# Block 2's last attention: queries in three parts, compressed steps and output rows between heads, branches by four heads in turn

## The chip, the cores and the metric

The kernel runs on one core of a Trainium2 chip. The metric is the device time of one launch in microseconds (us), median of three runs. Five engines work side by side from their own queues and meet at semaphores: PE (TensorE, matmuls), DVE (VectorE), ACT (ScalarE), POOL (GpSimd) and SP (SyncE, which issues the weight loads).

## What is computed

Two transformer stacks run one behind the other on 256 tokens of width 1024. Block 1 has two layers (three kinds of heads, a gated FFN, a per-layer gate). Block 2 has a convolution layer and then the layer that matters here:

```python
z = rmsnorm(x) @ b_w_in                       # 768 query columns, 36 gate columns, 256 memory-query columns
kv = rmsnorm(x, kv_norm) @ w_kv_shared        # six parts of two groups of 64
kc = rmsnorm(compress(kv[0])); vc = compress(kv[1])   # 15 compressed rows: gelu(flat @ w1) @ w2
# for each of 12 heads, three branches with gates g0, g1, g2:
y = g0 * softmax(q @ kc + bias, masked) @ vc  # compressed
y += g1 * softmax(q @ ks + bias) @ vs         # selected; every block is selected at this length
y += g2 * softmax(q @ kw + bias) @ vw         # window; wider than the sequence
y_mem = softmax(qm @ mem_k) @ mem_v           # 4 heads, no mask
x = x + concat(y, y_mem) @ w_out              # then the last FFN: x + relu(rms(x) @ up)^2 @ down
```

`q`, `kc`, `ks`, `kw` and `qm` are normalised by head (a sum of squares over 64 columns, then a power of -1/2).

## The kernel before, in words

Every weight product is made in three matmuls on numbers split in two parts: `w_hi` and `x_hi` are rounded copies, `w_lo` and `x_lo` what is left. A weight arrives as a **piece** of up to 128x2048 in one of three `raw` buffers; ACT rounds it (L731), DVE takes the difference (L1228), and PE uses it out of one of three slots. `split_upto` on both engines states, at points written out by hand in their queues, up to which piece they have split; `used(stage, i)` splits what piece i of a stage has made room for.

All queues are hand-ordered. In the stage of this change (block 2, second layer) each engine does the following:

- PE runs `wide_product` for `kv` (chunks of 512 and 256 columns) and for `b_in` (chunks of 512, 512 and 36 columns), each chunk 16 steps (8 row blocks, 2 token halves) of three matmuls (`by_tokens`, L2062 to L2064). Chunks alternate between banks 4, 5 and 6, 7, and ACT and DVE empty one half each (`wide_evac`, L983 and L1318).
- Then the keys are doubled, squared and summed (L1888, L1891), POOL makes the factors (`head_rsqrt`, L665), DVE scales them (L1901), and `units(kv_units())` transposes them on PE (L2119). One pass over all queries does the same for the 16 query heads (L1910 to L1915, L1940).
- The compressed rows follow: `flat` (L1927), its two parts, 96 matmuls (L2760 to L2762), Gelu (L1180), transposes (L2769), copies (L1949), 8 matmuls (L2777), a norm over the compressed keys (L1955 to L1961), the block-diagonal values `vdiag` (L1966, L1969), the query transposes, then scores (L2792), softmax (L1984 to L1992), transposes (L2799), values (L2810) and `outputs`.
- `attention(nsa_jobs(0) + nsa_jobs(1))` then runs 24 heads, 12 of the selected branch and then 12 of the window branch, and `attention(mem_jobs(1))` the four memory heads. A head is: scores on PE (L2300), bias and maximum on DVE (L1379; L1376 without bias), Exp on ACT (L1004), transposes on PE (L2310), a copy on DVE (L1391), values on PE (L2328 to L2330). Scores, transposes and outputs have two banks each. Behind every fourth head `outputs` scales four heads and adds them to `xs` (L1338 to L1354).
- At the end `to_T` transposes all of `xs` (L2089), ACT and DVE split it (L923, `rest_T`), and `tall_product` multiplies by the four pieces of `w_out`; `residual` (L1267, L1252) follows, and the last FFN.

Block 1 has a loop `heads(l)` of another kind: scores, transposes and outputs have one bank each, and `out_rows` puts four (or two) **units** of the following product between the scores and the transposes of a head. A unit is three matmuls of 128x256 (`by_weights`, L2070 to L2072).

Of the kernel before, what the change touches and what calls it, by code (L numbers as in the profile page):

```python
# [94 lines left out]
def plan():  # L95
# [29 lines left out]
    for l in range(DEPTH):  # L125
        if l == 0:
            add(("a_in", l), wide("a_w_in_2", 0, A_IN))
        else:
            add(("kv", l), wide("w_kv_shared_2", 0, 6 * NSA_G * HD))
            add(("b_in", l), wide("b_w_in_2", 0, B_IN))  # L130
            for which in range(2):
                add(("cmp", which), [sub("cmp_w1_2", which, k0, KD, (0, CMP_HID)) for k0 in (0, KD)])
        add(("w_out", l), tall("w_out_2", l, KD))
# [30 lines left out]
def place(use, k):  # L164

    if use[0] == "o":
        k = 2 * W_O.index(k // 2) + k % 2
    return (KD * USES.index(use) + k) % XR
# [85 lines left out]
def bass_two_blocks(nc, weights, x_in, p_in, cols_in, consts_in, onehot_in, tables_in, final_in, mem_in,  # L254
                    w2_in, out):
    ctx = ExitStack()
    with ctx:
# [48 lines left out]
        def carver(region, size):  # L306
# [99 lines left out]
        vdiag = cmpT.rearrange("p b s -> p (b s)")[:, 0:NSA_H * HD].rearrange("p (a d) -> p a d", a=NSA_H)  # L406
        flat = xflat[:, 0:2 * 480].rearrange("p (w l g c) -> p w l g c", w=2, l=16, g=NSA_G)
# [21 lines left out]
            tok_a tok_d iq_a blk_done dkk_ready dk_t dk_a rt_d lss_mm lss_in cat_t cat_a cat_d sb_r mk_ready""".split()  # L429
# [47 lines left out]
        def query_units():  # L477
            return (plain(z1, 0, 6, q8[:, 0:6, :], COLS[("b_q_gain_2", 0)])
                    + plain(z1, NSA_H * HD + 3 * NSA_H, 2, q8[:, 6:8, :], COLS[("mem_q_gain_2", 1)]))
# [26 lines left out]
        NJ = MLA_H + DSA_H  # L506

# [112 lines left out]
        def _(pool):  # L620
# [39 lines left out]
            def head_rsqrt(m):  # L660

                n["hn"] += 1
                pool.wait_ge(E["hn_sq"], n["hn"])
                link(nc.gpsimd.tensor_scalar(hms[:, 0:m], hss[:, 0:m], 1.0 / HD, EPS, ALU.mult, ALU.add))
                nc.gpsimd.tensor_tensor(hrs[:, 0:m], hms[:, 0:m], expo[:, 0:m], ALU.pow).then_inc(E["hn_r"], 1)  # L665
# [37 lines left out]
            head_rsqrt(DEPTH * NT * MEM_H)  # L703
            factors(NORM["mix", 0])
            head_rsqrt(NT * MEM_H)
# [3 lines left out]
            head_rsqrt(2 * NT * NSA_G)  # L709
            head_rsqrt(NT * (NSA_H + MEM_H))  # L710
            head_rsqrt(NSA_G)
# [4 lines left out]
        def _(act):  # L716
# [415 lines left out]

            wide_evac(("mem_kv", 0), 2 * MEM_W, mkv[0], mrs)
# [11 lines left out]
            for l in range(DEPTH):  # L1145
                if l == 0:
# [7 lines left out]
                    attention(mem_jobs(0))  # L1154
                else:
                    for d in range(2):
                        rounded(("mix", 1), ("mix", 1), d)

                    def passed():

                        for d in range(2, KD):
                            act.wait_ge(E["x_free"], d - 1)
                            rounded(("mix", 1), ("mix", 1), d)

                    wide_evac(("kv", 1), 6 * NSA_G * HD, kv, ("mix", 1), passed)
                    ahead(ACT.Sigmoid)
                    wide_evac(("b_in", 1), B_IN, z1, ("mix", 1))
                    act.wait_ge(E["wide_a"], n["wide"])
                    act.wait_ge(E["wide_d"], n["wide"])
                    nc.scalar.activation(gate[:, :, :], z1[:, :, NSA_H * HD:NSA_H * HD + 3 * NSA_H], ACT.Sigmoid  # L1170
                                         ).then_inc(E["gat_done"], 1)
                    ahead(ACT.Gelu_apprx_tanh)
                    evac_units(kv_units())
                    act.wait_ge(E["flat_ready"], 1)
                    for w in range(2):
                        nc.scalar.activation(flatR[0][w], flat[:, w].rearrange("p l g c -> p (l g c)"), ACT.Copy
                                             ).then_inc(E["fhi"], 1)
                    for w in range(2):
                        act.wait_ge(E["piece_used"], FIRST[("cmp", w)] + 2)
# [32 lines left out]
        def _(dve):  # L1212
# [604 lines left out]
            for l in range(DEPTH):  # L1817
# [55 lines left out]
                else:  # L1873
                    for d in range(2):
                        rest(GAIN["mix", 1], ("mix", 1), d)
# [993 lines left out]
```

## Time and profile before

| | us |
|---|---|
| median of 3 runs | 1569.39 (1568.0 to 1572.04) |
| the profiled execution | 1570.65, its span 1568.9 |
| PE busy | 1445.7 (92% of the span) |
| DVE busy | 899.4 (57%) |
| ACT busy | 679.7 (43%) |
| POOL busy | 172.5 (11%) |
| mean granted clock of PE | 0.945 of 2.4 GHz |

All stretches are in us from the start of the span. The stage of the change runs from about 1162 to about 1379; what is behind it is the last FFN.

### The profile page before, as it was taken

What the parts mean: (1) busy time and instruction counts of PE and PEld (TensorE: products, weight loads), DVE (VectorE), ACT (ScalarE), POOL (GpSimd) and SP (SyncE); (2) the same over time, 40 slices, a digit from 0 to 9 for tenths busy, and PEclk for the clock granted to TensorE, in tenths of its full rate; (3) what the DMA queues carried; (4) which work ended last, traced back from release to release, by engine and by line L of the source; (5) the groups of instructions that cost most, each with busy time, mean ns of one, the idle gap of its engine ahead of it and who ended that gap; (6) DMA issues with size and microseconds to landing.
All of it is one profiled execution on the core that took longest, in us unless ns stands there. A gap on an engine that the chain in (4) does not pass through costs nothing.

```text
span 1568.9 us, 24443 instructions
## 1 busy us (share of the span) xinstructions
PE 1445.7 (92%) x10298; PEld 1357.7 (87%) x10298; DVE 899.4 (57%) x1224; ACT 679.7 (43%) x961; POOL 172.5 (11%) x146
## 2 busy tenths in 40 slices
PE   7998999999899899999999869899997578899998
PEld 6997999999799799999976759899986467889997
DVE  5576654556647665555666554545565657365554
ACT  5534544334454454344555423434454324254442
POOL 2002100001200220000122001110030100010000
PEclk9999999999899999999999959999998679799999
DMA  8621365555543137765443603454555110045652
GB/s 229 187 99 59 114 206 188 173 179 164 137 142 107 55 108 231 224 197 185 152 141 115 223 17 108 137 203 172 184 180 172 65 52 1 29 160 180 196 179 90
DMA packets 159656, 225.09 MB, mean 143 GB/s; under 512 B 20105, under 2 KB 126601, under 8 KB 159548
## 3 DMA queue, kind: packets, MB, share of 16 engines
q1 hardware_dynamic: 159548, 223.55, 44.1%
q8 instruction: 81, 1.33, 0.4%
q14 instruction: 27, 0.22, 0.0%
HBM read 222.44 MB, written 1.09 MB: 142 GB/s over the span
## 4 chain that ended last, share of the span: by engine, by line
PE 81%; DVE 11%; issue 4%; ACT 3%; POOL 1%; DMA 0%; DVEq 0%; SPq 0%; ACTq 0%; POOLq 0%
PE ps L2070 16%; PE ps L2072 16%; PE ps L2071 16%; PE ps L2062 5%; PE ps L2064 4%; PE ps L2063 4%; PE ps L2349 2%; DVE xT L1252 2%; DVE w_lo L1228 2%; PE ps L2350 2%; PE ps L2351 2%; ACT w_hi L731 1%; PE ps L2300 1%; PE ps L2310 1%; DVE h L1267 1%
## 5 line engine op out<-in xcount | busy, mean ns | idle before, releaser
L1228 DVE TENSOR_TENSOR w_lo<-raw,w_hi 128x2048 fp32r<-128x2048 f32 (+4 forms) x209 | 478.2, 2294 | 301.9 <-ACT w_hi L731 299.5
L2070 PE MATMUL ps<-xT,w_hi 128*128 128x256 f32 x1600 | 462.1, 289 | 9.5 <-DVE w_lo L1228 8.6
L731 ACT ACTIVATE w_hi<-raw 128x2048 fp32r<-128x2048 f32 (+4 forms) x209 | 392.1, 1880 | 178.4 <-PE ps L2072 92.7
L2071 PE MATMUL ps<-xT,w_hi 128*128 128x256 f32 x1600 | 457.0, 286 | 0.0
L2072 PE MATMUL ps<-xT,w_lo 128*128 128x256 f32 x1600 | 456.9, 286 | 0.0
L2070 PEld LDWEIGHTS ps<-xT,w_hi 128*128 128x128 f32 x1600 | 311.7, 195 | 12.6 <-DVE w_lo L1228 9.4
L2071 PEld LDWEIGHTS ps<-xT,w_hi 128*128 128x128 f32 x1600 | 311.7, 195 | 0.5
L2072 PEld LDWEIGHTS ps<-xT,w_lo 128*128 128x128 f32 x1600 | 311.3, 195 | 0.0
L2070 PE MATMUL ps<-hT,w_hi 128*128 128x256 f32 x640 | 182.7, 285 | 5.4 <-DVE hT L1714 4.6
L2071 PE MATMUL ps<-hT,w_hi 128*128 128x256 f32 x640 | 182.2, 285 | 0.0
L2072 PE MATMUL ps<-hT,w_lo 128*128 128x256 f32 x640 | 182.1, 285 | 0.0
L2070 PEld LDWEIGHTS ps<-hT,w_hi 128*128 128x128 f32 x640 | 124.0, 194 | 6.3 <-issue 4.9
L2071 PEld LDWEIGHTS ps<-hT,w_hi 128*128 128x128 f32 x640 | 124.0, 194 | 0.0
L2072 PEld LDWEIGHTS ps<-hT,w_lo 128*128 128x128 f32 x640 | 123.9, 194 | 0.0
L674 POOL TENSOR_TENSOR work<-work,PTb 128x512 f32<-128x512 f32 x38 | 50.9, 1339 | 460.6 <-ACT work L1034 310.1
L2062 PE MATMUL ps<-w_hi,xT 128*128 128x512 f32 (+3 forms) x224 | 88.3, 394 | 12.9 <-DVE w_lo L1228 5.6
L1711 DVE TENSOR_TENSOR work<-work,ps 128x512 f32<-128x512 f32 x54 | 37.1, 687 | 94.3 <-POOL work L674 58.2
L2349 PE MATMUL ps<-xT,w_hi 128*128 128x256 f32 (+1 forms) x288 | 86.3, 300 | 4.4 <-DVE w_lo L1228 4.4
L1044 ACT ACTIVATE hT<-work 128x512 fp32r<-128x512 f32 x54 | 34.1, 632 | 126.5 <-DVE work L1711 126.5
L2064 PE MATMUL ps<-w_hi,xT 128*128 128x512 f32 (+3 forms) x224 | 85.7, 383 | 0.0
L2063 PE MATMUL ps<-w_lo,xT 128*128 128x512 f32 (+3 forms) x224 | 85.6, 382 | 0.0
L2351 PE MATMUL ps<-xT,w_lo 128*128 128x256 f32 (+1 forms) x288 | 83.5, 290 | 0.0
(311 smaller groups left out, 2067.4 us busy)
## 6 DMA issues: line engine op xcount, KB each, us to landing
raw<-in_w_up_dram SPq DMA_DIRECT2D x54, 1024.0 KB, 5.4
raw<-in_w_down_dram SPq DMA_DIRECT2D x54, 1024.0 KB, 5.0
raw<-in_w_gate_dram SPq DMA_DIRECT2D x22, 1024.0 KB, 5.3
raw<-in_w_in_dram SPq DMA_DIRECT2D x14, 1024.0 KB, 5.3
raw<-in_a_w_in_dram SPq DMA_DIRECT2D x10, 1024.0 KB, 5.2
raw<-in_w_o_dram SPq DMA_DIRECT2D x8, 1024.0 KB, 5.0
raw<-in_w_ple_gate_dram SPq DMA_DIRECT2D x8, 1024.0 KB, 5.0
raw<-in_w_out_dram SPq DMA_DIRECT2D x8, 1024.0 KB, 5.0
```

Source lines behind the costliest of these rows:

```text
L674: nc.gpsimd.tensor_tensor(g, g, spread.unsqueeze(1).broadcast_to([P, 2, S]), ALU.mult).then_inc(E["ff_r"], 1)
L731: nc.scalar.activation(w_hi[:, p % RH, 0:piece_width(p)], raw[:, p % RR, 0:piece_width(p)], ACT.Copy).then_inc(E["hi_ready"], 1)
L1228: nc.vector.tensor_tensor(w_lo[:, p % RH, 0:w], raw[:, p % RR, 0:w], w_hi[:, p % RH, 0:w].bitcast(F32), ALU.subtract).then_inc(E["lo_ready ...
L1711: nc.vector.tensor_tensor(hid[:, b, :], gact[:, b, :], PS[2 * b + per_up - 1][:, :], ALU.mult).then_inc(E["ff_hid"], 1)
L2062: nc.tensor.matmul(out_, x(0, k)[:, tok], w[0][:, kk, c0:c1], start=start, stop=False)
L2063: nc.tensor.matmul(out_, x(0, k)[:, tok], w[1][:, kk, c0:c1], start=False, stop=False)
L2064: return nc.tensor.matmul(out_, x(1, k)[:, tok], w[0][:, kk, c0:c1], start=False, stop=stop)
L2070: nc.tensor.matmul(out_, w[0][:, kk, c], x(0, k), start=start and j == 0, stop=False, skip_group_check=True)
L2071: nc.tensor.matmul(out_, w[0][:, kk, c], x(1, k), start=False, stop=False, skip_group_check=True)
L2072: return nc.tensor.matmul(out_, w[1][:, kk, c], x(0, k), start=False, stop=stop, skip_group_check=True)
L2349: nc.tensor.matmul(out_, hi, x(0, k), start=k == 0 and j == 0, stop=False, skip_group_check=True)
L2351: i = nc.tensor.matmul(out_, lo, x(0, k), start=False, stop=k == KD - 1, skip_group_check=True)
```

## The change

The product `b_in` becomes three: `memq` (256 columns), `q 0` (512) and `q 1` (292 columns, the gates among them), each with its own squares (now on ACT), sums, factors and scaling. The key transposes stand inside `q 0`, the memory-query transposes behind `q 1`, the others between the two halves of the compressed rows' 96 matmuls. POOL takes `flat`, the zeroing and `vdiag`; ACT takes the copies of L1895 and L1949. The memory heads come first, and the 24 others follow as four of the selected branch, the same four of the window branch, and so on. The remaining compressed steps stand between heads, and the loop takes the form of `heads(l)`: one bank for scores (0), transposes (2) and outputs (3), with 48 of the 64 units of the output product beside the last 14 heads. `w_out`'s pieces come in the order 3, 0, 1, 2.

```diff
+            add(("memq", l), [sub("b_w_in_2", 0, 0, KD, (B_IN - MEM_W, MEM_W))])
+            for c, c0, w in ((0, 0, 512), (1, 512, B_IN - MEM_W - 512)):
+                add(("q", c), [sub("b_w_in_2", 0, k0, 4, (c0, w)) for k0 in (0, 4)])
...
+            sel, win = nsa_jobs(0), nsa_jobs(1)
+            return mem_jobs(1) + [job for a in range(0, NSA_H, 4) for branch in (sel, win) for job in branch[a:a + 4]]
...
+        BESIDE_2 = ((0, 0, 4), (0, 4, 7), (0, 7, 10), (0, 10, 13), (0, 13, 16),
+                    (1, 0, 4), (1, 4, 7), (1, 7, 10), (1, 10, 13), (1, 13, 16), (2, 0, 4), (2, 4, 8), (2, 8, 12), (2, 12, 16))
```

On POOL:

```diff
+            head_rsqrt(0, 2 * NT * NSA_G)
+            head_rsqrt(8, NT * MEM_H)
+            compressed_rows()
+            head_rsqrt(16, NT * 8)
+            link(nc.gpsimd.memset(gel4, 0.0))
+            nc.gpsimd.memset(kcT, 0.0)
+            nc.gpsimd.memset(tflat[:, 0:768], 0.0).then_inc(E["zeroed"], 1)
+            head_rsqrt(0, NT * 4)
+            head_rsqrt(8, NSA_G)
+            values_apart()
```

On ACT, the last part of the new `key_rows`:

```diff
+                used(("cmp", 0), 0)
+                evac_units(query_units(0))
+                used(("cmp", 0), 1)
+                gelu(0)
+                used(("cmp", 1), 0)
+                gelu(1)
+                evac_units(query_units(1))
...
+                i.then_inc(E["rep_done"], 1)
+                ahead(ACT.Exp)
```

On DVE, the last part of its `key_rows`:

```diff
+                dve.wait_ge(E["hn_r"], 5)
+                scaled(16, 8, 0)
+                m0 = B_IN - MEM_W
+                wide_evac(("q", 1), m0 - 512, z1[:, :, 512:m0], ("mix", 1))
+                dve.wait_ge(E["zsq"], 4)
+                head_sums(0, 8, LbF[:, 0:512])
+                evac_units(query_units(2))
+                dve.wait_ge(E["hn_r"], 6)
+                scaled(0, 4, 512)
+                used(("cmp", 0), 0)
```

On DVE, the new loop and what follows it:

```diff
+                    if i == 5:
+                        dve.wait_ge(E["kct_mm"], 1)
...
+                        k.then_inc(E["kct_ready"], 1)
+                        group(0)
...
+                    if i in (11, 12, 13):
+                        compressed_out(4 * (i - 11))
+                    if i in (9, 13, 17, 21, 25):
+                        group(i // 4 - 1)
...
+                    move_pT(i)
+                    if i == 1:
+                        used(("cmp", 1), 1)
+                group(6)
+                used(("w_out", 1), 2)
+                rest_pair(4)
```

On ACT, behind its loop:

```diff
+                rounded_pair(4)
+                used(("w_out", 1), 2)
```

On PE, behind the three products, and the loop:

```diff
+                hidden_rows(0)
+                pe.wait_ge(E["qn_ready"], 3)
+                units(query_units(0))
+                hidden_rows(1)
+                pe.wait_ge(E["qn_ready"], 4)
+                units(query_units(1))
+                units_moved()
...
+                    if i and not jobs[i - 1].causal:
+                        pe.wait_ge(E["e_done"], NT * J)
+                    else:
+                        pe.wait_ge(E["l_done"], NT * J)
...
+                    if i % 4 == 0 and i:
+                        pe.wait_ge(E["o_evac"], G0 + (0, 1, 2, 6, 7, 8, 9)[i // 4])
...
+                scores(0)
+                gelu_turned(1)
+                for i in range(NL):
+                    if i in (6, 16, 22):
+                        pe.wait_ge(E["o_evac"], G0 + {6: 1, 16: 6, 22: 8}[i])
+                        turned_pair({6: 6, 16: 0, 22: 2}[i])
+                    if i + 1 < NL:
+                        scores(i + 1)
+                    compressed(i)
+                    if i == 14:
+                        pe.wait_ge(E["o_evac"], G0 + 5)
+                    if i >= 14:
+                        out_rows(*BESIDE_2[i - 14])
+                    transposes(i)
+                    if i:
+                        values(i - 1)
+                values(NL - 1)
+                pe.wait_ge(E["o_evac"], G0 + 10)
+                turned_pair(4)
+                pe.wait_ge(E["lo_ready"], p + 4)
+                pe.wait_ge(E["xlo"], x0 + KD)
+                last_blocks(p + 3, x, (2 * W_O[3], 2 * W_O[3] + 1), 4)
```

`compressed(i)` holds the 8 matmuls of L2777 at i = 1, the two key transposes at 4, the 24 scores of L2792 at 5, the six transposes of L2799 at 8 and the values of L2810 at 10, 11 and 12, the last two behind a wait for the output before them to be taken out of their one bank (7).

## Rows read from the trace of the kernel before

**Rows 1.** Page, part 1: busy time, share of the span, instructions.
```profile
PE 1445.7 (92%) x10298; PEld 1357.7 (87%) x10298; DVE 899.4 (57%) x1224; ACT 679.7 (43%) x961; POOL 172.5 (11%) x146
```

**Rows 2.** Windows: stretch, length, busy of PE, PEld, DVE, ACT, POOL; clock, DMA, GB/s.
```profile
1162.40:1208.00 45.60, 45.53 (x244) 39.76 (x244) 28.14 (x27) 21.85 (x27) 7.64 (x4) 0.97 0.56 170
1208.00:1228.00 20.00, 3.68 (x16) 3.28 (x16) 15.93 (x32) 6.66 (x10) 7.61 (x4) 0.50 0.28 101
1228.00:1281.20 53.20, 34.19 (x176) 28.74 (x176) 25.51 (x48) 11.80 (x12) 0.90 (x2) 0.67 0.23 79
1281.20:1334.30 53.10, 46.44 (x314) 40.11 (x313) 37.59 (x146) 23.56 (x96) 0.00 (x0) 1.00 0.01 1
1334.30:1351.90 17.60, 14.41 (x64) 11.63 (x64) 6.59 (x14) 3.98 (x16) 0.00 (x0) 0.61 0.00 0
```

**Rows 3.** Timeline of PE, products: start, us, engine, line, operation, shape.
```profile
1173.41 0.28 PE L2062 MATMUL ps<-w_hi,xT 128*128 128x256 f32 x1
...
1179.61 0.40 PE L2062 MATMUL ps<-w_hi,xT 128*128 128x512 f32 x1
...
1201.39 0.18 PE L2062 MATMUL ps<-w_hi,xT 128*128 128x36 f32 x1
```

**Rows 4.** Groups of DVE by form, 1157 to 1281: busy, mean ns, idle before.
```profile
L1228 DVE TENSOR_TENSOR w_lo<-raw,w_hi 128x2048 fp32r<-128x2048 f32 x13 | 30.6, 2371 | 19.3 <-ACT w_hi L731 19.3
```

**Rows 5.** Groups of ACT by form, the same stretch.
```profile
L731 ACT ACTIVATE w_hi<-raw 128x2048 fp32r<-128x2048 f32 x12 | 22.6, 1902 | 6.2 <-PE ps L2064 6.2
...
L951 ACT ACT_TABLE_LOAD x3 | 3.8, 1283 | 0.1
```

**Rows 6.** Groups of POOL by form, the whole span.
```profile
L665 POOL TENSOR_TENSOR hrs<-hms,expo 128x16 f32<-128x16 f32 x1 | 2.9, 2912 | 0.1
```

**Rows 7.** Groups of PE by form, 1157 to 1281: compressed steps.
```profile
L2810 PE MATMUL ps<-work,PTb 128*128 128x256 f32 x12 | 4.9, 590 | 0.6 <-DVE PTb L1998 0.6
...
L2777 PE MATMUL ps<-work 128*128 128x64 f32 x16 | 3.6, 422 | 6.5 <-DVE work L1949 6.5
L2792 PE MATMUL ps<-work 128*128 128x32 f32 x24 | 3.5, 311 | 0.6 <-DVE work L1976 0.6
```

**Rows 8.** Chain that ended last, the 24 heads: start, us, what.
```profile
1286.17 0.85 PE ps L2300 x4
...
1288.11 0.85 PE ps L2300 x4
...
1295.30 0.55 PE ps L2310 x3
...
1303.66 0.55 PE ps L2310 x3
```

**Rows 9.** Timeline of DVE: start, us, line, operation; idle before, releaser.
```profile
1164.34 5.58 DVE L1228 TENSOR_TENSOR w_lo<-raw,w_hi 128x2048 fp32r<-128x2048 f32 x2
...
1292.02 0.20 DVE L1338 RECIPROCAL rinv<-rows 128x8 f32<-128x8 f32 x1
...
1293.80 0.42 DVE L1379 CUSTOM_DVE_ANT_0 Lb<-ps,work 128x256 f32<-128x256 f32 x1
```

**Rows 10.** Timeline of PE, block 1's head loop with four units beside a head.
```profile
549.94 0.92 PE L2583 MATMUL ps<-work 64*128 64x256 f32 x4
...
553.35 0.92 PE L2583 MATMUL ps<-work 64*128 64x256 f32 x4
```

**Rows 11.** Timeline of PE, the memory heads at the lower clock.
```profile
1338.42 2.07 PE L2300 MATMUL ps<-work 64*128 64x256 f32 x4
1340.43 1.11 PE L2310 MATMUL ps<-cst,Pb 128*128 128x128 f32 x4
...
1343.07 2.07 PE L2300 MATMUL ps<-work 64*128 64x256 f32 x4
```

**Rows 12.** Timeline of DVE behind the output product.
```profile
1378.69 0.69 DVE L1267 TENSOR_TENSOR h<-h,ps 128x512 f32<-128x512 f32 x1
...
1384.01 5.02 DVE L1228 TENSOR_TENSOR w_lo<-raw,w_hi 128x2048 fp32r<-128x2048 f32 x2
```

More of the change, by code:

```diff
@@ L164, in place @@
 def place(use, k):
-    if use[0] == "o":
+    if use[0] == "o" or use == ("out", 1):
         k = 2 * W_O.index(k // 2) + k % 2
@@ L702, in _ @@
             sums(NORM["mix", 0])
-            head_rsqrt(DEPTH * NT * MEM_H)
+            head_rsqrt(0, DEPTH * NT * MEM_H)
             factors(NORM["mix", 0])
-            head_rsqrt(NT * MEM_H)
+            head_rsqrt(0, NT * MEM_H)
             norm(("mlp", 0))
@@ L1154, in _ @@
                     attention(mem_jobs(0))
+                    rounded_T(2, lambda part_, k: xT[:, part_, place(("out", 0), k), :], None, at=6)
                 else:
[L1156 to L1179, printed above, removed]
-                        nc.scalar.activation(act_hid[0:NSA_G * NCMP, w, :], PS[w][0:NSA_G * NCMP, 0:CMP_HID],
-                                             ACT.Gelu_apprx_tanh).then_inc(E["gel_done"], 1)
-                        split_upto(FIRST[("cmp", w)] + 2 + RH)
@@ L1191, in _ @@
-                    n["G"] += 3
-                    n["O"] += NSA_H
-                    attention(nsa_jobs(0) + nsa_jobs(1))
-                    attention(mem_jobs(1))
-                rounded_T(2 if l == 0 else KD, lambda part_, k: xT[:, part_, place(("out", l), k), :], None,
-                          at=6 if l == 0 else 0)
+                    last_heads()
                 p = FIRST[("w_out", l)]
@@ L1872, in _ @@
                     attention(mem_jobs(0))
+                    rest_T(2, lambda part_, k: xT[:, part_, place(("out", 0), k), :], None, at=6)
                 else:
-                    for d in range(2):
-                        rest(GAIN["mix", 1], ("mix", 1), d)
-                    def rests_():
-                        for d in range(2, KD):
-                            rest(GAIN["mix", 1], ("mix", 1), d)
-                    wide_evac(("kv", 1), 6 * NSA_G * HD, kv, ("mix", 1), True, rests_)
@@ L2000, in _ @@
-                    for a in range(0, NSA_H, 4):
-                        outputs([HD * (a + j) for j in range(4)], n["O"],
-                                csum.rearrange("p (t a) -> p a t", t=NT)[:, a:a + 4, :], (a, 0))
-                        n["O"] += 4
-                    attention(nsa_jobs(0) + nsa_jobs(1))
-                    attention(mem_jobs(1))
-                rest_T(2 if l == 0 else KD, lambda part_, k: xT[:, part_, place(("out", l), k), :], None,
-                       at=6 if l == 0 else 0)
+                    last_heads()
@@ L2823, in _ @@
                     n["x"] -= 6
-                tall_product(("w_out", l), ("out", l), 4)
+                    tall_product(("w_out", 0), ("out", 0), 4)
+                else:
+                    last_heads()
                 mlp(("ffn2", l), ("mlp", l), FF2 // 256, False)
```

631 lines of the change are left out of this document (421 added, 210 removed).

## Prediction, made before the changed kernel ran

> **What bounds the kernel now.** I read the busy shares first: PE is at 92% [rows 1], so time can only come from stretches where PE idles or runs at half clock. Windows over the stage show where these are [rows 2]. The products up to 1208 are dense at 0.97. From 1208.0 to 1281.2 PE is busy 3.7 + 34.2 of 73.2 us, at 0.50 and 0.67. The 24 heads take 53.1 us at 1.00, the memory heads 17.6 us at 0.61. The output product is over when the last `h` is added at 1378.7 [rows 12]. The idle stretch is a chain through DVE, ACT and POOL (factors, splits, Gelu, copies) with PE waiting at each link; nothing else lies beside it. DVE itself is busy 41 of those 73 us, so it is the engine to watch once the links overlap.
>
> **1. The product in three chunks.** Between 1179.6 and 1201.4 stand two chunks of 512, 10.9 us each [rows 3]. The chunk of 256 before them takes 6.2, and the 36 columns take 6.6 (1201.4 to 1208.0, [rows 2, 3]), as much as 256. New: 5.9 + 10.9 + 6.6 = 23.4 instead of 28.4. Gain 5.
>
> **2. Keys, queries, compressed rows, until the first scores.** PE's work from 1179.6: 23.4 for the products, 32 transposes at about 0.15 (3 take 0.5 in a head) 4.8, 96 matmuls at 0.12 (a unit's rate, step 4) 11.5: 40. I followed the queues with the durations of rows 4 to 6: a split costs ACT 1.9, DVE 2.3, a factor step through POOL 2 to 3.
> - The key transposes need their factors at 1191.2, when four of eight blocks of `q 0` are done (1191.0): no stall; 2 us if POOL is late.
> - Products end at 1205.7. DVE has the sums of `q 0` at 1205.3, waits 3.4 for POOL's 16 factors (2.9, [rows 6]), scales 1.4, and only then splits the second compressed piece: ready at 1212.4. PE is done with the first at 1209.2: 3.2 idle.
> - The fourth compressed piece stands behind the third factor step: ready at 1221.1, PE idle 1.7. All 96 are done at 1224, the first scores start at 1225.8; before, at 1281.2.
> - What the trace of before doesn't show: `flat` on POOL. It may run from 1195.7 to 1203 unnoticed (0.9 us for each of 8). Where POOL adds ran beside them, two splits took 5.6 instead of 4.6 [rows 9]; so 0 to 2 us. I add 1.5 here for this and for a clock that falls in the 3.2 us hole: first scores at 1227.3.
>
> **3. The loop's start.** Behind the first scores ACT still copies twice, loads Exp's table (1.28, [rows 5]) and makes two Exps (1.1): PE waits from 1227.3 to 1230.5 of the undisturbed count. The Trainium skill, ScalarE: Activation LUTs, "What ACT_TABLE_LOAD costs", adds a drain of about 1.4 us to each switch; by it this hole would be 4.6, not 3.2, and the forecast 1.4 later. The row shows 1.28 alone.
>
> Before, two holes of 2 us around the first memory head were enough to drop the clock, and the memory heads, with PE never idle, did not bring it back: 4.65 us each, 2.0 of it scores [rows 11], at 0.61 over the stretch [rows 2]. I take the same here. With one bank each head's scores also wait for the Exps of the one before. First scores to the first scores of a biased head: 21.5 us at half clock (4 x 4.65 less what moves to the next head, plus the 8 matmuls of L2777, 3.7, [rows 7], plus the hole). At full clock it would be 16.9.
>
> **4. The 24 heads.** A head is 1.94 on PE (1286.17 to 1288.11, [rows 8]), 8.36 for four with `outputs` (1295.30 to 1303.66). With four units between it is 3.41 [rows 10], so a unit is 0.36 and is not hidden: PE is the bound, and the 48 units bring 17.3 with them. What the loop adds are holes, as outputs have one bank now. DVE's group takes 1.78 (1292.02 to 1293.80, [rows 9]) and stands ahead of `move_pT`, values of the next head wait for it: 0.95 (scores) + 0.57 (bias) + 1.78 = 3.3 us after the head's start, where PE is ready at 1.2 without units, at 2.3 with three and 2.6 with four.
> - Steps 3 (rest) to 8, with the 24 score matmuls of L2792 (3.5 slow) behind a key copy: 27.0, half of it at half clock (17.3 at full clock). I let the clock come back at step 6 to 8, where 4 and 6 more transposes stand.
> - Step 9: 4.4 (hole 2.0).
> - Steps 10 to 13: 2.6, 4.9, 4.2, 4.9, as the compressed outputs share bank 7 and DVE takes them out one a step (holes 0, 2.3, 1.6, 3.0): 16.6, and 3 more for a clock that falls in them. L2810's matmuls are 4.9 slow [rows 7].
> - Steps 14 to 27: 14 x 1.94 - 0.3 + 48 x 0.36 + 0.9 (two pairs of transposes) + 2.8 (holes at 17, 21, 25) + 0.6 = 48.6, and 2.5 for the first units at half clock: 51.1.
>
> **5. The end.** Queue order matters here. Behind the last values DVE makes its group (1.8), PE transposes a pair (0.5), ACT rounds it (0.8) and splits a piece of the last FFN (1.9, [rows 5]), DVE then splits it (2.3, [rows 4]) *ahead* of `rest_pair`(0.75), and only then the last 16 units can run: 8.1 us, nearly all idle. Then 5.8 for the units and 3 for half clock at their start: 16.9.
>
> **Sum.** 1227.3 + 21.5 + 27.0 + 4.4 + 19.6 + 51.1 + 16.9 = 1367.8 against 1378.7: 10.9. Part of step 5 comes back: before, two FFN pieces are split behind the residual (5.0, [rows 12]) and PE has about 2 idle and a slow stretch there; with one of them done early I give 2.5 back. Gain 13.4. The rest of the span (190 us) and the 1.75 us around it stay. The profiled execution's 1570.65 is 1.3 above the median: 1570.65 - 13.4 = 1557.3, on the median **1556**.
>
> **Rivals.**
> - *The clock holds through the loop's start* (the hole in step 3 is shorter than counted). For it: the heads before kept 1.00 with a hole every fourth head. Against: two holes of 2 us lost it in the memory heads. Then 1225.8 + 16.9 + 17.3 + 4.0 + 18.6 + 51.1 + 16.9 = 1350.6, gain 28.1 + 2.5: 1539.
> - *Half clock until the units come.* Nothing in the first ten heads brings it back: steps 7 and 8 cost 5.0 more, steps 9 to 13 7 more: 1568, no change.
> - *Slower: the units don't bring it back at once either.* A head with four units is 3.41 at full clock and 6.8 at half. The place is steps 14 to 27, the price 3.4 a step, and it decides from the first such step on: three steps give 1578. For it: group holes at 17, 21 and 25. Against: block 1's loop with the same units holds full rate [rows 10].
> - *The overlap is better than my hand count*: waits of step 5 and of the compressed outputs (15 us in all) partly vanish on top of a held clock: 1528.
>
> The Trainium skill, SBUF — State Buffer, states that DVE and GpSimd share a port pair that one instruction holds to its end. By it each of POOL's 8 adds and 13 instructions for `vdiag` could hold a DVE instruction for its whole length, and the loop would start 2 to 4 us later. The two slow splits in rows 9 speak for it; it stays inside the range.
>
> **How the numbers follow.** Forecast 0.42 (1548 to 1564); held clock 0.25; better still 0.07; no change 0.15; slower 0.11. The range for 8 in 10 leaves out most of "slower" and of "better": 1532 to 1571. A measurement of this kernel can tell about 0.3% (4.7 us) from no change. Faster: 0.42 + 0.25 + 0.07 = 0.74; same 0.15; slower 0.11.
>
> **What would show it.** First scores near 1227 and PE busy over 40 of the 48 us before; granted clock near 0.5 from 1231 to about 1265, and again around steps 11 to 14; PE waits of 2 to 3 us for `xs` or `rinv` at bank 7 and bank 3; some 8 us between the last values and the last 16 units, ended by DVE's `xT`. It would be wrong if the clock is near 1.00 through the memory heads, if DVE's queue starts the loop later than 1232, or if the units run at half clock.

## The result, and the profile after

The changed kernel takes **1565.1 us** (median of 15 runs, 1560.43 to 1568.24); the kernel before took 1570.75 on the same chip (15 runs). The ratio is **0.9967, with a 95% interval of 0.9959 to 0.9975**: about 5 us faster where 13.4 were forecast, less than half. The time lies inside the wide range (1532 to 1571) and the direction held; the size did not, nor did the point forecast of 1556. The profiled execution took 1565.9, its span 1564.1, 4.75 less than the profiled one of before.

The page's busy shares answer to [rows 1]; the clock of the 40 slices follows.

```profile
PE 1458.2 (93%) x10298; PEld 1367.7 (87%) x10298; DVE 887.5 (57%) x1188; ACT 684.3 (44%) x975; POOL 182.2 (12%) x174
...
PEclk9999999999999999999999959999999656899999
```

PE's instructions are as many as before, but PE is busy 12.5 us longer: it idles less and runs longer at half clock. In the slices 32 to 35 (1212 to 1369) the clock reads 6, 5, 6, 8. The windows of the stage answer to [rows 2]; their borders are the first scores of a step.

```profile
1162.50:1205.10 42.60, 42.49 (x262) 38.32 (x263) 33.05 (x38) 27.69 (x39) 16.52 (x17) 1.00 0.50 154
1205.10:1224.80 19.70, 15.00 (x114) 12.79 (x112) 15.50 (x15) 12.11 (x13) 6.93 (x7) 0.91 0.64 220
1224.80:1245.60 20.80, 17.00 (x64) 13.37 (x62) 8.69 (x16) 8.12 (x23) 0.62 (x2) 0.61 0.36 124
1245.60:1277.00 31.40, 30.24 (x121) 26.74 (x120) 11.91 (x43) 7.83 (x29) 3.90 (x14) 0.50 0.05 17
1277.00:1280.50 3.50, 2.20 (x14) 1.75 (x13) 2.09 (x8) 0.99 (x4) 0.00 (x0) 0.98 0.00 0
1280.50:1307.30 26.80, 20.31 (x66) 16.21 (x65) 9.49 (x31) 3.94 (x16) 0.00 (x0) 0.50 0.00 1
1307.30:1361.20 53.90, 51.47 (x337) 46.65 (x336) 26.58 (x84) 17.88 (x58) 0.00 (x0) 0.90 0.12 40
1361.20:1377.20 16.00, 8.44 (x55) 8.07 (x56) 8.27 (x14) 5.51 (x11) 0.00 (x0) 0.68 0.19 66
```

Row by row: the products; the compressed rows up to the first scores (1224.8, before 1281.2); steps 0 to 2; steps 3 to 8; step 9; steps 10 to 13; steps 14 to 27; the end, to the last addition to `h`. The overlap works: the first scores stand 56 us earlier. But from there to step 14 the clock is 0.61, 0.50, 0.98, 0.50, while the 24 heads of before ran at 1.00 throughout [rows 2]. The costliest waits of PE from 1208 to 1380 (engine, line, what it waited for; us in total, times, the longest) are:

```profile
PE ps L2274 <- DVE xT L2065: 5.6, 1, 5.6
PE ps L2946 <- DVE xs L2033: 5.1, 4, 2.7
PE ps L2884 <- DVE w_lo L1361: 3.8, 1, 3.8
PE ps L2920 <- ACT Pb L1264: 3.8, 2, 2.9
PE ps L3005 <- DVE xs L2033: 2.3, 1, 2.3
PE ps L2771 <- DVE xs L2033: 2.0, 1, 2.0
PE ps L3005 <- DVE xs L2035: 1.5, 1, 1.5
PE ps L2946 <- DVE xs L2035: 1.3, 1, 1.3
PE ps L2984 <- DVE work L2093: 1.2, 1, 1.2
```

Every hole that the prediction named is there, nearly in its size; none is long beside the nearly 80 us at half clock (1229.3 to 1277.1, 1280.5 to 1311.3). Which one costs most is seen beside the clock. PE at step 9:

```profile
1276.97 0.97 PE L2920 MATMUL ps<-work 64*128 64x256 f32 x4
1277.88 0.55 PE L2929 MATMUL ps<-cst,Pb 128*128 128x128 f32 x3
1279.72 0.43 PE L2946 MATMUL ps<-work,PTb 128*128 128x64 f32 x2 [1.30 <-DVE xs L2035]
...
1280.54 1.65 PE L2920 MATMUL ps<-work 64*128 64x256 f32 x4
```

The same scores take 0.97 us before the wait of 1.30 and 1.65 behind it. The full clock had come back at 1277.1, in the step behind the one with the six transposes, and was gone again at 1280.5; it stayed away to 1311.3. DVE's queue shows why PE waited (bias and maximum of head 10 first, then the group):

```profile
1277.98 0.42 DVE L2013 CUSTOM_DVE_ANT_0 Lb<-ps,work 128x256 f32<-128x256 f32 x1 [1.35 <-PE ps L2920]
...
1278.54 0.20 DVE L2046 RECIPROCAL rinv<-rows 128x8 f32<-128x8 f32 x1
...
1278.98 0.69 DVE L2035 TENSOR_TENSOR xs<-ps,rinv 128x512 f32<-128x512 f32 x1
```

DVE stood idle 1.35 us ahead of the bias; PE had the outputs of heads 4 to 7 done at 1277.0, for most of that time, and DVE took them out only behind the bias.

### The profile page after: what moved, and what is told of

Its sections match the earlier page's. It is cut to its first block, busy times and chain, and to the rows that moved or that the text cites. A ratio compares the mean times of both kernels' runs of the same rounds, so it can differ in the third digit from the quotient of the medians.

```text
span 1564.1 us, 24440 instructions
## 1 busy us (share of the span) xinstructions
PE 1458.2 (93%) x10298; PEld 1367.7 (87%) x10298; DVE 887.5 (57%) x1188; ACT 684.3 (44%) x975; POOL 182.2 (12%) x174
## 4 chain that ended last, share of the span: by engine, by line
PE 81%; DVE 11%; issue 3%; ACT 3%; POOL 1%; DMA 0%; DVEq 0%; SPq 0%; ACTq 0%; POOLq 0%
PE ps L2274 16%; PE ps L2276 16%; PE ps L2275 16%; PE ps L2266 4%; PE ps L2267 4%; PE ps L2268 4%; DVE w_lo L1361 2%; PE ps L2920 2%; PE ps L2553 2%; DVE xT L1385 2%; PE ps L2554 2%; PE ps L2555 2%; ACT w_hi L781 1%; DVE h L1400 1%; PE ps L2787 1%
## 5 line engine op out<-in xcount | busy, mean ns | idle before, releaser
L2274 PE MATMUL ps<-xT,w_hi 128*128 128x256 f32 x1600 | 464.4, 290 | 13.4 <-DVE w_lo L1361 6.9
L2266 PE MATMUL ps<-w_hi,xT 128*128 128x512 f32 (+3 forms) x224 | 86.3, 385 | 16.4 <-DVE w_lo L1361 7.7
L2553 PE MATMUL ps<-xT,w_hi 128*128 128x256 f32 (+1 forms) x288 | 86.3, 300 | 4.4 <-DVE w_lo L1361 4.4
L2268 PE MATMUL ps<-w_hi,xT 128*128 128x512 f32 (+3 forms) x224 | 83.5, 373 | 0.0
L2554 PE MATMUL ps<-xT,w_hi 128*128 128x256 f32 (+1 forms) x288 | 83.5, 290 | 0.0
```

The costliest lines, as they stand in the source:

```text
L2266: nc.tensor.matmul(out_, x(0, k)[:, tok], w[0][:, kk, c0:c1], start=start, stop=False)
L2268: return nc.tensor.matmul(out_, x(1, k)[:, tok], w[0][:, kk, c0:c1], start=False, stop=stop)
L2274: nc.tensor.matmul(out_, w[0][:, kk, c], x(0, k), start=start and j == 0, stop=False, skip_group_check=True)
L2553: nc.tensor.matmul(out_, hi, x(0, k), start=k == 0 and j == 0, stop=False, skip_group_check=True)
L2554: nc.tensor.matmul(out_, hi, x(1, k), start=False, stop=False, skip_group_check=True)
```

## The experiments

"Stage" in the table is the time in the profiled execution from the first matmul of the `kv` product to the first of the last FFN (before 1162.40 to 1384.14, after 1162.52 to 1382.67). It leaves out what differs ahead of the stage from one execution to another: nothing is edited there, but the stage starts at 1158.2 to 1158.3 in the profiled executions of e_group, e_best3 and e_best4, and between 1160.9 and 1163.8 in all others. Each median is of 4 to 15 runs. Each ratio is to the kernel before as it ran beside that kernel (medians 1568.96 to 1570.75), so ratios and stages compare across rows somewhat better than medians.

| kernel | median, us | ratio to before (95%) | stage, us |
|---|---|---|---|
| before | 1570.75 | | 221.7 |
| after | 1565.1 | 0.9967 (0.9959 to 0.9975) | 220.2 |
| e_nounits | 1591.2 | 1.0142 (1.0125 to 1.0159) | 246.0 |
| e_fill | 1571.9 | 1.0013 (1.0003 to 1.0023) | 225.8 |
| e_dense | 1567.9 | 0.9985 (0.9974 to 0.9996) | 223.6 |
| e_early | 1567.3 | 0.9977 (0.9962 to 0.9992) | 222.4 |
| e_end | 1559.1 | 0.9938 (0.9923 to 0.9953) | 213.0 |
| e_g9 | 1557.7 | 0.9912 (0.9878 to 0.9946) | 209.6 |
| e_banks3 | 1555.2 | 0.9905 (0.9890 to 0.9920) | 209.8 |
| e_not9 | 1553.2 | 0.9897 (0.9882 to 0.9912) | 208.1 |
| e_warm | 1552.6 | 0.9889 (0.9872 to 0.9907) | 208.0 |
| e_best3 | 1544.3 | 0.9836 (0.9808 to 0.9863) | 198.8 |
| e_group | 1542.6 | 0.9824 (0.9808 to 0.9841) | 198.9 |
| e_best1 | 1540.4 | 0.9808 (0.9786 to 0.9830) | 196.0 |
| e_hole3 | 1538.4 | 0.9801 (0.9786 to 0.9815) | 192.2 |
| e_best2 | 1535.7 | 0.9777 (0.9760 to 0.9793) | 188.8 |
| e_best6 | 1531.5 | 0.9763 (0.9750 to 0.9777) | 185.5 |
| e_best5 | 1529.0 | 0.9722 (0.9690 to 0.9754) | 182.8 |
| e_best4 | 1525.2 | 0.9719 (0.9684 to 0.9754) | 178.8 |

All edits are to the changed kernel. The added matmuls are one line, called WARM here; nothing reads what they write:

```python
nc.tensor.matmul(PS[7][:, :], q8[:, 0, 0:P], q8[:, 0:2, :].rearrange("p b s -> p (b s)"), start=True, stop=True)
```

**Do the units bring the clock back?** The part of the change with the 48 units in the loop is undone.

```diff
-                    if i >= 14:
-                        out_rows(*BESIDE_2[i - 14])
...
                 values(NL - 1)
+                for i in range(3):
+                    out_rows(i, 0, 16)
```

> Edit: that part of the change is undone which sets 48 units beside the last 14 heads; all 64 stand behind the last head, and ACT and DVE split the pieces they free there. Theory T: without units nothing brings the clock back, steps 14 to 27 run at 0.50, 14 x 3.6 = 50 us, and 48 units behind them cost 17.3 and 2 more at their start: 53.9 becomes about 70, so 1580 to 1586. Rival (the clock comes back by itself about then, as it held 1.00 through the 24 heads without units in the kernel before): 14 x 2.1 + 17.3 = 47, so 1558 to 1562.

Measured 1591.2, beyond the theory's side. The window over steps 14 to 27:

```profile
1305.70:1361.00 55.30, 50.27 (x184) 41.90 (x183) 21.68 (x82) 14.13 (x56) 0.00 (x0) 0.50 0.00 1
```

These are heads of the kind that ran at 1.00 before; entered at half clock they stay there, 3.58 us each. So the units are what restores the clock at step 14 of the changed kernel. Behind the loop PE also waited 10.0 us for DVE's `xT`, as the splits had moved there: that is much of the surplus.

**Units earlier.** Twelve of the 48 go to steps 8 to 12.

```diff
+                plan_ = {8: [(0, 0, 0), (0, 0, 1)], 9: [(0, 1, 0), (0, 1, 1)], 10: [(0, 0, 2), (0, 0, 3)],
+                         11: [(0, 0, 4), (0, 0, 5), (0, 1, 2)], 12: [(0, 1, 3), (0, 1, 4), (0, 1, 5)],
+                         14: [(0, 0, 6), (0, 0, 7), (0, 1, 6), (0, 1, 7)]}
```

> Edit: of the 16 units of w_out's first piece, 12 (the columns of banks 4, 5 and 6) are moved ahead to steps 8 to 12 (2, 2, 2, 3, 3), the last 4 stand at step 14, none at 15 and 16, and the other 32 at steps 17 to 27. The count of matmuls is the same. Theory T (only dense units bring the clock back): half clock ends at step 9 or 10 instead of 14, worth some 6 of the 26.8 us of steps 10 to 13, and the units also lie in the holes of 1.3, 2.3, 1.5 and 2.7 us there, worth up to 4: 1554 to 1558. Rival (two or three units beside a head are too few, or something else brings it back): the steps stay at 0.50, the 12 units cost 0.7 each there but partly in holes: 1562 to 1566.

Measured 1567.3: no gain, both expectations missed, the rival by less. The hole at step 9 shrank to 0.54 us and the clock held to 1287.4, but the waits for `xs` at steps 11 to 13 (2.27, 1.54, 3.03 us) did not shrink: by the queues (argued, not tested), the units delay the scores behind whose bias DVE takes the outputs, as much as they delay PE. The clock did come back behind the units of step 12, at 1301.1, but it was gone again from 1304.5 to 1331.9, from inside the wait of 3.03 us on. That is steps 14 to 18: the bare 15 and 16, and also 14, 17 and 18 with their four, three and three units. So units beside a head do not restore the clock at once wherever they stand.

**Work in the hole at the loop's start.** Thirteen WARM lines behind `gelu_turned(1)`.

> Edit: 13 matmuls of 128x512 into the unused bank 7 stand between the second Gelu transposes and the loop, so PE has about 3 us of dense work in the 3.0 us hole in which it waits for the first two Exps (1226.2 to 1229.1). Nothing else is changed; the results of the 13 aren't used. Theory H (the hole drops the clock): the granted clock stays at 1.00 through the memory heads and steps 3 to 8; these 52 us come to about 36, so 1565.1 less 12 to 20: 1545 to 1553. Theory T (the heads' own work is too thin to hold or regain full clock, whatever stands ahead of them): the clock is at 0.50 within the first two memory heads as before the edit, and the time is 1563 to 1567.

```profile
L3011 PE MATMUL ps<-work 128*128 128x512 f32 x26 | 11.4, 596 | 0.0
```

Measured 1571.9, beyond the ranges of both theories. The 13 calls are 26 passes of PE and took 11.4 us, not 3: my price was off by almost four, and the hole was overrun by 8.3. The first memory heads ran at full clock, and it fell at 1243.0, at the end of the 16 matmuls of 64 columns (L2971). That is for theory T, but a wait of 1.32 us (for an Exp) ended 2.5 us before, so it is no proof of thin work.

**Work at step 4.** Four WARM lines ahead of `scores(5)`.

> Edit: 4 matmuls of 128x512 (0.87 us each at full clock, 1.74 at half, as the 13 in the hole took 11.4) stand in the unused bank 7 ahead of the scores of step 4; nothing else is changed, and their results aren't used. They cost 5 to 7 us. Theory K (the clock is kept by heads that find it full, as the 24 heads of the kernel before kept 1.00, and only not regained by heads that find it half): after them steps 4 to 8 (27.1 us from the sixth scores to the eleventh) take 16 to 18 and steps 9 and 10 some 3 less, so 1556 to 1562. Theory L (with one bank each and the thin matmuls of the compressed steps, heads lose full clock within one or two, as the memory heads did behind the 13 matmuls): steps 5 to 8 are back at 0.50, and the time is 1567 to 1572.

Measured 1567.9. The clock came back at 1252.6, during the added matmuls, and was gone at 1259.4, 0.5 us behind the wait of 1.16 us for the key copy of step 5 and inside the 24 matmuls of 32 columns: theory L by its number, with a hole and thin matmuls both at the fall.

**DVE's order in the loop.** This is the run that turned the reading.

```diff
                 for i in range(NL):
+                    if i in (11, 12, 13):
+                        compressed_out(4 * (i - 11))
+                    if i in (9, 13, 17, 21, 25):
+                        group(i // 4 - 1)
                     if i + 1 < NL:
                         logits(i + 1)
...
-                    if i in (11, 12, 13):
-                        compressed_out(4 * (i - 11))
-                    if i in (9, 13, 17, 21, 25):
-                        group(i // 4 - 1)
```

> Edit: on DVE the compressed outputs (steps 11 to 13) and the groups (steps 9, 13, 17, 21, 25) stand ahead of the bias and maximum of the next head instead of behind it. Theory: the holes at bank 3 and bank 7 (1.3, 2.3, 1.5, 2.7, 0.9, 0.9 and 0.55, together 10.2 us) shrink by the 0.57 us of the bias and the wait for the scores ahead of it, to about a third each: 4 to 7 us less, 1558 to 1561. Rival (the next head's Exps, now 0.7 to 2 us later, are what PE waits for instead): 1564 to 1566.

Measured **1542.6**, 22.5 us below the changed kernel (21.3 in the stage), where 4 to 7 were expected. DVE and PE at step 9:

```profile
1272.90 0.20 DVE L2046 RECIPROCAL rinv<-rows 128x8 f32<-128x8 f32 x1 [0.27 <-PE ps L2948]
1273.14 0.17 DVE L2040 TENSOR_TENSOR rinv<-rinv,work 128x8 f32<-128x8 f32 x1
1273.35 0.69 DVE L2035 TENSOR_TENSOR xs<-ps,rinv 128x512 f32<-128x512 f32 x1
1273.96 0.42 DVE L2013 CUSTOM_DVE_ANT_0 Lb<-ps,work 128x256 f32<-128x256 f32 x1
```

```profile
1273.65 0.55 PE L2929 MATMUL ps<-cst,Pb 128*128 128x128 f32 x3
1274.10 0.43 PE L2946 MATMUL ps<-work,PTb 128*128 128x64 f32 x2
...
1274.91 0.92 PE L2920 MATMUL ps<-work 64*128 64x256 f32 x4
```

The group runs in DVE's idle time, the values wait for nothing, and the next scores take 0.92. The windows: up to step 8, from step 9 into step 14, and the rest of the loop nearly to its end:

```profile
1224.90:1272.80 47.90, 45.85 (x176) 39.28 (x176) 19.26 (x56) 12.68 (x42) 4.50 (x15) 0.50 0.10 33
1272.80:1289.60 16.80, 14.62 (x88) 12.26 (x88) 12.02 (x43) 5.13 (x21) 0.00 (x0) 1.00 0.00 1
1289.60:1334.00 44.40, 44.40 (x319) 41.18 (x319) 25.39 (x80) 17.56 (x58) 0.00 (x0) 0.96 0.15 49
```

Steps 9 to 13 end at 1288.0: they take 15.2 instead of 30.3 us, at 1.00 and with no units beside them. PE waits 0.72 and 1.47 us in them; behind the second the clock fell, at 1289.6, for 3.4 us. So heads without units keep a full clock that they enter with, here for 15 us and in the kernel before for 53.

**One hole alone**, from both sides: the early group of step 9 only, and all early ones but that.

```diff
+                    if i == 9:
+                        group(1)
                     if i + 1 < NL:
                         logits(i + 1)
...
-                    if i in (9, 13, 17, 21, 25):
+                    if i in (13, 17, 21, 25):
```

> Edit: of the early groups only the one of step 9 stands ahead of the bias of the next head. In the changed kernel the clock is back for 3.4 us at step 9 (1277.3) and falls again behind the hole of 1.3 us there. Theory M (holes of about 1 us and more decide: each takes the clock for many us): without this hole the clock stays at 1.00 until the hole of step 11 (2.3 us), so steps 9 and 10 take 3 to 4 us less and the rest stays: 1560 to 1562. Theory T (the heads' thin work loses it anyway, and the early groups gave their 22 us in another way): 1564 to 1566, with half clock from 1280.

> Edit, to the changed kernel: all groups and compressed outputs stand early on DVE as in the run of the early groups, except the one of step 9, which stays behind the bias and maximum of head 10. One hole of 1.3 us is thus put back. Theory M (the hole at step 9 loses the clock, nothing regains it until the units): half clock again from 1280 to about 1305, 9 to 12 us longer than the 1542.6 of the early groups: 1551 to 1555. Rival (the clock comes back by itself within two steps, as no other hole follows): 1543 to 1547.

Measured 1557.7 and 1553.2. The windows of e_not9 behind the hole of step 9:

```profile
1280.30:1290.50 10.20, 10.20 (x33) 8.33 (x33) 3.78 (x13) 1.97 (x8) 0.00 (x0) 0.50 0.01 2
1290.50:1297.30 6.80, 5.33 (x34) 4.45 (x33) 5.37 (x19) 1.40 (x6) 0.00 (x0) 1.00 0.00 0
1297.30:1307.60 10.30, 10.30 (x42) 9.30 (x42) 2.08 (x10) 2.54 (x12) 0.00 (x0) 0.50 0.00 0
```

Taken from the changed kernel, the hole of 1.3 us gives 7.4 us (10.6 in the stage); put back into the kernel with early groups, it costs 10.6 (9.2 in the stage). One reordered call on DVE is worth six to eight times its wait. Theory M has the time of e_not9 right and the course only in part: the clock came back at 1290.5, before any unit, and the wait of 1.47 us at step 13 took it a second time. In e_g9 the clock outlived the wait of 2.27 at full clock and fell only at 1291.8, behind the next of 1.54, so theory M's "until the hole of step 11" was too strict, and the gain larger than expected. The length of a wait alone does not say whether the clock falls behind it: in e_early the same wait of 2.27 us took it.

**Compressed outputs in three banks, in one piece.**

```diff
-                    if i in (10, 11, 12):
-                        a = 4 * (i - 10)
+                    for a in range(0, NSA_H, 4) if i == 10 else ():
...
-                            pe.wait_ge(E["o_evac"], G0 + 2 + a // 4)
-                        o = PS[7][:, :].rearrange("p (a t d) -> p a t d", a=4, t=NT)
+                            pass
+                        o = PS[7 - a // 4][:, :].rearrange("p (a t d) -> p a t d", a=4, t=NT)
```

> Edit: the 12 matmuls of the compressed outputs (L3005), which steps 10, 11 and 12 hold in thirds through one bank, all stand in step 10, in banks 7, 6 and 5. The waits for bank 7 (2.3 and 1.5 us) go, and 6.2 us of denser work (128x256 between two loads) stand in one piece, as in the kernel before, where the clock was back at 1.00 at 1280.7, at the end of these 12. Theory: the clock comes back at step 10 or 11 and steps 11 to 13 (21.4 us) take some 9 with the hole at step 13: 4 to 10 us less, 1555 to 1561. Rival (the clock stays at half): only the 3.8 us of waits go, 1561 to 1562.

Measured 1555.2, as the theory said: both waits for bank 7 are gone, and steps 9 to 13 take 22.1 instead of 30.3 us at a mean clock of 0.73: it came back at 1288.5, at the end of the twelve matmuls in one piece. With the early groups (e_best1) it adds little if anything, as the same stretch is already at full clock; no run has it as the only difference there.

**The end of the stage.**

```diff
+                used(("w_out", 1), 2)
                 rounded_pair(4)
-                used(("w_out", 1), 2)
...
                 group(6)
+                rest_pair(4)
                 used(("w_out", 1), 2)
-                rest_pair(4)
```

> Edit: at the end of the stage ACT splits the piece of the last FFN ahead of its two rounding copies, and DVE makes the rest of the last pair of xs columns ahead of its own split. Theory: the 5.6 us in which PE waits for DVE's rest (1364.25 to 1369.87) shrink to about 1.5, as rounding ends at 1364.9 and the rest takes 0.75; the stage ends 3.5 to 4 us sooner and half clock behind the hole may go too: 1560.5 to 1562. Rival: the FFN's start then waits for the split that was put behind, and the time is given back: 1564 to 1566.

Measured 1559.1. The wait is 1.63 instead of 5.63 us:

```profile
1361.71 0.55 PE L2274 MATMUL ps<-xT,w_hi 128*128 128x256 f32 x1 [1.63 <-DVE xT L2065]
```

The split behind it is hidden. Of the 7.2 us in the stage the edit gave 3.8. The other 3.4 lie ahead of it and are not its doing: PE's last transposes start 197.2 us into the stage instead of 200.6, as in this execution the clock did not fall around step 19 and was back for 3.4 us at 1300.2. So single executions of unedited code can differ by this much.

**Adding up.**

> Edit: the order at the end of the stage, the three banks with all 12 matmuls in step 10, and the early groups of the other runs together. If they add up and the clock is back from step 10 or 11: 6 + 6 + 4 = 16 less than 1565.1, 1549; if they share the same time (the holes lie in the stretch that the clock shortens): 1551 to 1556.

Measured 1540.4: below both expectations, because e_group alone had given 22.

**Steps 0 to 8.** Here the early groups change nothing, and half clock still cost the most. The added work was sized by the 0.87 us of e_fill: three WARM lines in the hole, one in each of steps 0 to 3, and DVE's key copy of step 5 ahead of `logits(6)`.

```diff
                 gelu_turned(1)
+                for _ in range(3):
+                    WARM
...
                         scores(i + 1)
+                    for _ in range(1 if i < 4 else 0):
+                        WARM
```

> Edit, to the changed kernel: three matmuls of 128x512 (0.87 us each, bank 7, results unused) in the hole at the loop's start, one more in each of steps 0 to 3 behind the scores, and the key copy of step 5 on DVE ahead of the next head's bias, which takes the hole of 1.16 us there. Groups stay where they were. Theory M: no hole of a microsecond is left before step 9, so the clock stays at 1.00 from the first scores to the hole of step 9 (1224.8 to 1278, 53 us, become 37 to 40 with the added work in it), and falls there: 1550 to 1554. Theory T: the clock falls in the memory heads as it did behind the 13 matmuls, and the 7 added ones cost 2 to 4: 1566 to 1569.

> Edit: the order at the end of the stage, the early groups, the early key copy and the seven added matmuls together. Theory M: full clock from the first scores to the end: 1540.4 (the three other edits together) less 13 to 16: 1525 to 1529. Theory T: the added work costs 2 to 4 and gives nothing: 1541 to 1545.

> Edit: as the one before but without the seven added matmuls: order at the end, early groups, early key copy, one bank for the compressed outputs. The memory heads and steps 4 to 8 stay at half clock behind the hole of 3 us at the loop's start, the key copy gives its 1.2 us: 1537 to 1541 by theory M and by theory T; it is the base against which the added matmuls of the other kernel are read.

Measured 1552.6, 1535.7 and 1544.3. The first lies in theory M's range, but by luck: the course was another. The second lies between the two theories, the third 3 us above its range. The clock held from the first scores through all memory heads, for the first time, and then fell at 1251.0, in the middle of step 5's score matmuls, in e_warm:

```profile
1247.74 0.92 PE L2921 MATMUL ps<-work 64*128 64x256 f32 x4
1248.59 3.29 PE L2985 MATMUL ps<-work 128*128 128x32 f32 x24
1251.70 0.88 PE L2930 MATMUL ps<-cst,Pb 128*128 128x128 f32 x3
```

No idle time stands in these rows, and none in the list of waits from 1244 on. So theory M (holes alone) falls here, and T alone had fallen with the early groups. Of the theories written down D is left: the clock falls behind holes and during matmuls of few columns alike. The e_best3 base shows that the return at step 8 is no sure thing: in its profiled run the clock came back only at 1282.6.

**Only the hole filled.**

> Edit: the order at the end, the early groups, the early key copy and only the three matmuls of 128x512 in the hole at the loop's start, none beside the memory heads. Theory D (what counts is how much PE streams in a while, holes and matmuls of few columns alike): the memory heads, with holes of 0.4 to 1 us and the 16 matmuls of 64 columns, lose the clock by step 1 or 2: 1539 to 1543, as without them. Rival (the one hole of 3 us was the cause): full clock through to step 5 as with all seven: 1533 to 1536.

Measured 1538.4, just below D's range, with the course that D expects. The clock survived the start and fell at 1233.9, at step 1, behind a wait of 1.31 us for an Exp. This window of it, up to step 9, is the plainest row of the study:

```profile
1234.00:1270.70 36.70, 36.70 (x147) 32.10 (x146) 15.59 (x45) 9.16 (x32) 4.51 (x15) 0.50 0.10 29
```

PE is busy 36.70 of 36.70 us and stays at half clock.

**Work among the thin matmuls.** Four WARM lines among the twelve score matmuls of step 5.

```diff
                             for a in range(0, NSA_H, 2):
+                                if a % 6 == 0:
+                                    WARM
```

> Edit: the kernel with the order at the end, early groups, early key copy and seven added matmuls, and four more of 128x512 (0.87 us each) spread among the 12 score matmuls of 32 columns in step 5, where the clock fell at 1251.0 with PE never idle. Theory D: the clock holds there and steps 5 to 9, some 24 us of which ran at half, take 12 less, for 3.5 us of added work: 1535.7 less 6 to 9: 1527 to 1530. Rival (the fall at 1251 has another cause, or comes one step later): 1536 to 1540.

Measured **1525.2**, 2 us below the range of theory D; in the stage 10.0 less than e_best2. The profiled execution (1520.4) has full clock in four windows from the first scores to the last ones:

```profile
1220.60:1241.20 20.60, 19.55 (x99) 13.21 (x99) 10.33 (x23) 9.11 (x27) 3.78 (x12) 1.00 0.45 152
1241.20:1256.00 14.80, 13.87 (x89) 11.01 (x88) 7.47 (x29) 5.09 (x19) 0.70 (x3) 1.00 0.00 1
1256.00:1270.40 14.40, 13.40 (x84) 11.34 (x84) 10.20 (x38) 5.70 (x23) 0.00 (x0) 1.00 0.00 1
1270.40:1321.00 50.60, 48.05 (x350) 43.92 (x349) 31.06 (x99) 20.65 (x63) 0.00 (x0) 1.00 0.14 43
```

Its four runs lie in two groups, 1520 and 1530, and those of e_best5 likewise (one at 1519.5, three at 1529). The profiled executions of the two kernels, 1520.4 and 1529.7, show where such a difference can lie: 5.3 us ahead of the stage (it starts at 1158.28 and 1163.55) and 4.1 in it.

> Edit: as the one before, with two added matmuls in the hole of 1.5 us at step 13 and two each in the two holes at the end (1.95 and 1.63 us), in banks 4 and 0. They keep the clock over 6.8 us of half clock at 1285 and 6.8 at the end, for 1 to 2 us by which they overrun their holes: 2 to 5 less than the one before: 1523 to 1527; if the added work overruns more than it keeps: 1528 to 1531.

> Edit: the kernel with the order at the end, early groups, early key copy and eleven added matmuls, and two more of 128x512, one each ahead of the transposes of steps 8 and 9, where PE waited 0.9 us for DVE's copy at full clock and where one profiled run still fell to half for 13.7 us. Theory D: the clock holds in every run, so they stand together at 1519 to 1523 where the kernel without the two had two of four at 1520 and two at 1530. Rival (the fall comes with where in the stage the control looks, and moves to another thin place): the runs stay apart, 1520 to 1532.

Measured 1529.0 and 1531.5 (five runs, 1530.9 to 1534.9). Neither improves on e_best4, and e_best6 missed both of its expectations. In both profiled runs the clock fell at 1261, as step 8 began, behind a wait of 0.93 us ahead of step 7's transposes:

```profile
1260.09 0.52 PE L2930 MATMUL ps<-cst,Pb 128*128 128x128 f32 x3 [0.93 <-DVE PTb L2024]
...
1261.15 1.65 PE L2921 MATMUL ps<-work 64*128 64x256 f32 x4
```

(These rows are e_best5's.) The two matmuls of e_best6 stand ahead of the transposes of steps 8 and 9, behind that wait, so this run does not test whether filling it keeps the clock. The execution of e_best4 has the same wait of 0.93 us (ending at 1254.8) and kept the clock. Why it falls there in some executions and not in others stays open, and with it whether D is the whole account.

## Why the prediction was right and where it was wrong

**Products and first scores: right to 2.5 us.** The chunk of 512 starts at 1185.49 (forecast 1185.5), the products end at 1205.1 (1205.7), the key transposes wait for nothing, the second compressed piece is ready at 1212.1 (1212.4) with PE idle 3.8 us (3.2). The fourth piece was there in time, so the first scores came at 1224.8, 2.5 earlier than forecast. `flat` on POOL took 4.9 us instead of about 7. The Trainium skill, SBUF — State Buffer, has DVE and GpSimd share a port pair; of the 2 to 4 us that I read into it, about 0.7 shows: beside POOL's adds DVE's split took 1.58 us, the same shape alone 1.37, and two scalings of 128x256 (L1944) took 1.27, the same two without them 0.76.

**Loop start: right in size.** PE waited 2.95 and 0.85 us (3.2 forecast). From the first scores to the first biased head 20.8 us passed (21.5). ACT's table load took 1.28 and the next Exp stood 1.3 behind the copy ahead of it, so the additional drain in the Trainium skill, ScalarE: Activation LUTs, "What ACT_TABLE_LOAD costs", does not show in this row.

**Steps 3 to 8: the step that failed first.** "I let the clock come back at step 6 to 8": it came back only as step 8 ended. 31.4 us instead of 27.0.

**Steps 9 to 13: the step that failed most.** The holes were right (1.3, 2.3, 1.5 and 2.7 against 2.0, 2.3, 1.6 and 3.0). The term "3 more for a clock that falls in them" was mis-sized: all of steps 10 to 13 ran at 0.50, 26.8 us instead of 19.6. By e_group, where steps 9 to 13 take 15.2 with 2.2 us of waits, the work is 13.0; so holes and clock cost 17.3 of the 30.3, 7.8 of it the holes and 9.5 the clock, where they stood for 11.9 in the sum (8.9 and 3). The prediction held waits and clock apart and gave the second a small price of its own; here the wait of 1.3 us at step 9 took a clock that without it lasted another 11 us (to 1291.8 in e_g9), and nothing brought it back before the units.

**Steps 14 to 27:** 53.9 instead of 51.1, as the clock fell once more at 1324.9, ahead of which a wait of 0.9 us stands. **The end:** 16.0 instead of 16.9, with the named culprit, the split ahead of `rest_pair`, confirmed by e_end.

The stage's terms add to 1377.2 instead of 1367.8: -2.5, -0.7, +4.4, -0.9, +7.2, +2.8, -0.9, in all 9.4. The FFN's start gave 3.3 instead of 2.5: the wait of 1.76 us for `w_lo` that stood there before is gone, and so are the 3.4 us at half clock around it. So 4.75 of the 13.4 us is left between the profiled executions (5.65 between the medians).

Slips in the sums that change nothing: the terms of steps 14 to 27 add to 48.4, not 48.6; rows 7 give 3.6 for L2777, not 3.7; and the sum of the held clock takes 4.0 and 18.6 for steps 9 to 13 without saying why not 4.4 and 16.6.

**The rivals.** "Half clock until the units come" is what the time nearly did: it adds 5.0 for steps 7 and 8 and 7 for steps 9 to 13, where steps 3 to 8 took 4.4 more and steps 9 to 13 took 6.3 more than forecast, and it got a chance of 0.15. Its reason, "nothing in the first ten heads brings it back", was not the cause: the clock came back at 1277.1, and a wait took it. "The clock holds" got 0.25 and fell at the first hole. "The units don't bring it back at once either" was wrong for this kernel, where the clock was back 2.4 us behind the first unit (the window from 1307.30, and e_nounits without them), but e_early shows that it can happen.

## What to carry to other kernels

Where a loop of short matmuls keeps the full clock but does not regain it, price a wait by the stretch at half clock behind it, not by its length: 1.3 us cost 7 to 11. Look for what stands in the waited-for engine's queue ahead of the thing waited for while that engine idles; moving two `if` blocks up there gave four times what the whole change gave. And when work is moved so that dense pieces leave and thin ones stay in a row, ask at each place where the clock can fall what comes behind it that would restore it: the same kind of heads that kept the full clock (the kernel before, e_group) did not regain it in 55 us (e_nounits).

## What was not expected of the hardware

- At half clock PE busy 36.70 of 36.70 us did not bring the clock back (e_hole3). The Trainium skill, TensorE: Matmul & The Clock Gate, "What's actually happening", has the array at the full rate once it has been kept busy; the row disagrees for heads of this kind, and the row decides.
- The clock fell with PE never idle, during 24 passes of 32 columns (e_warm at 1251.0).
- A matmul of 128x512 on these f32 tiles is two passes and takes 0.87 us at full clock: 13 of them took 11.4 us (e_fill).
- Work that nobody reads, eleven such matmuls of some 9.6 us, made the kernel 19 us faster than the same edits without it (e_best4 beside e_best3, 20.0 in the stage).
